# Last attention head reordered, seven-row expert turns spread apart, and the fourth output tile finished by VectorE inside the last turn

## What was changed

In the last head the scores of the second query block come before the turned mLSTM output, which goes to another bank, and VectorE's steps are put in another order; the first low parts of the output projection's operands, which GpSimd made once the attention was normed, are made by VectorE ahead of its last attention step, and ScalarE makes the second pair of high parts instead of GpSimd. In the expert stage turns 18, 21, 24 and 27 have seven gathered rows, turn 30 has five and turn 31 three, so the unrolled turns begin at 18. In turn 31 VectorE makes the whole fourth tile (residual, gate, moments, first scaling) from SBUF, the tiles are finished in the order 3, 0, 1, 2, and the residuals and vectors load in that order. The multiplication of `acc_x` by the gate moves into the turn, and tile 0's residual product on TensorE goes from the second group to the fourth.

```diff
-LAST = {NS - 4: range(168, 175), NS - 3: range(175, 182), NS - 2: range(182, 189), NS - 1: range(189, 192)}
-assert min(LAST) * ROWS == 168 and NS * ROWS == 192
+SEVEN = (18, 21, 24, 27)
+LAST = {}
+for _s in range(min(SEVEN), NS):
+    _p = _s * ROWS + sum(_s > v for v in SEVEN) - (_s == NS - 1)
+    LAST[_s] = range(_p, min(_p + ROWS + (_s in SEVEN) - (_s == NS - 2), NS * ROWS))
+assert LAST[NS - 1][0] % ROWS == SUPER - 1 and LAST[NS - 1][-1] == NS * ROWS - 1
...
-        MIX_EARLY, LOW_EARLY = 3, 1
+        MIX_EARLY, MIX_WHOLE = 2, 3
         s_mixl = sem("mixer_output_low")
         KEPT = 12
 
-        def mix_low(pool, u):
+        def mix_low(dve, u):
             ks = slice(u * OUK, (u + 1) * OUK)
-            pool.wait_ge(s_mh, u + 1)
-            pool.tensor_tensor(mixL[:, ks, :], mixT[:, ks, :], mixH[:, ks, :].bitcast(f32), ALU.subtract)
-            pool.drain()
-
-        def out_low(pool, c, u):
-            pool.wait_ge(s_oh, OUNITS * c + u + 1)
-            pool.sem_inc(s_passed)
-            pool.tensor_tensor(oL[:, u % 4, :, :], oR[:, u % 4, :, :], oH[:, u % 4, :, :].bitcast(f32), ALU.subtract).then_inc(s_ol, 1)
+            dve.wait_ge(s_mh, u + 1)
+            dve.tensor_tensor(mixL[:, ks, :], mixT[:, ks, :], mixH[:, ks, :].bitcast(f32), ALU.subtract).then_inc(s_mixl, 1)
+
+        def out_low(eng, c, u):
+            eng.wait_ge(s_oh, OUNITS * c + u + 1)
+            eng.tensor_tensor(oL[:, u % 4, :, :], oR[:, u % 4, :, :], oH[:, u % 4, :, :].bitcast(f32), ALU.subtract).then_inc(s_ol, 1)
...
+        def mix_high(eng, u):
+            ks = slice(u * OUK, (u + 1) * OUK)
+            eng.activation(mixH[:, ks, :], mixT[:, ks, :], ACT.Copy).then_inc(s_mh, 1)
+
+        def out_high(eng, c, u):
+            eng.wait_ge(s_o[u % 4], 16 * (2 * c + u // 4) + 16)
+            eng.activation(oH[:, u % 4, :, :], oR[:, u % 4, :, :], ACT.Copy).then_inc(s_oh, 1)
...
                     def last_stage_b(h):
-                        rot(h); scores(h, 0); m5(h); scores(h, 1)
-                        turn(h, 0); scores(h, 2); pv(h, 0); turn(h, 1); scores(h, 3); pv(h, 1)
+                        rot(h); scores(h, 0); scores(h, 1); m5(h)
+                        scores(h, 2); turn(h, 0); pv(h, 0); scores(h, 3); turn(h, 1); pv(h, 1)
                         turn(h, 2); pv(h, 2); turn(h, 3); pv(h, 3)
                         outT(h)
...
                     def last_stage_b(h):
-                        exps(h, 0); exps(h, 1); keep_wt(h, 0)
+                        exps(h, 0); exps(h, 1)
                         store(h, 0, ml_stored)
-                        exps(h, 2); keep_wt(h, 1); exps(h, 3); keep_wt(h, 2); keep_wt(h, 3)
+                        keep_wt(h, 0); exps(h, 2); keep_wt(h, 1); exps(h, 3); keep_wt(h, 2); keep_wt(h, 3)
+                        act.wait_ge(s_mix[0], 32)
+                        act.wait_ge(s_mh, 1)
+                        act.wait_ge(s_oh, 1)
+                        mix_high(act, 1); out_high(act, 0, 1)
...
                     stage(H - 1, False)
                     pool.wait_ge(s_mix[0], 32)
                     pool.sem_inc(s_passed)
-                    for u in range(MIX_EARLY):
-                        ks = slice(u * OUK, (u + 1) * OUK)
-                        pool.tensor_copy(mixH[:, ks, :], mixT[:, ks, :]).then_inc(s_mh, 1)
-                        pool.wait_ge(s_o[u], 16)
-                        pool.sem_inc(s_passed)
-                        pool.tensor_copy(oH[:, u, :, :], oR[:, u, :, :]).then_inc(s_oh, 1)
+                    pool.tensor_copy(mixH[:, 0:OUK, :], mixT[:, 0:OUK, :]).then_inc(s_mh, 1)
+                    pool.wait_ge(s_o[0], 16)
+                    pool.sem_inc(s_passed)
+                    pool.tensor_copy(oH[:, 0, :, :], oR[:, 0, :, :]).then_inc(s_oh, 1)
                     pool.wait_ge(dve_an, H)
                     pool.sem_inc(s_passed)
-                    for u in range(LOW_EARLY):
-                        mix_low(pool, u)
-                        out_low(pool, 0, u)
...
                         maxima(h, 0)
-                        ml_out(h)
-                        weights(h, 0); maxima(h, 1)
-                        weights(h, 1); maxima(h, 2); keep_att(h, 0)
-                        weights(h, 2); maxima(h, 3); keep_att(h, 1)
-                        weights(h, 3); keep_att(h, 2); keep_att(h, 3)
+                        ml_normed(h); maxima(h, 1); ml_kept(h)
+                        weights(h, 0); maxima(h, 2)
+                        weights(h, 1); keep_att(h, 0); maxima(h, 3)
+                        weights(h, 2); keep_att(h, 1)
+                        weights(h, 3); keep_att(h, 2)
+                        mix_low(dve, 0)
+                        out_low(dve, 0, 0)
+                        keep_att(h, 3)
                         att_norm(h)
...
-            TB = [(0, 1, 6, 7), (2, 3, 4, 5)]
+            HALVES = [slice(0, D // 2), slice(D // 2, D)]
+            TB = {0: (0, 1, 6, 7), 1: (2, 3, 4, 5), 2: (0, 1, 6, 7)}
+            ORDER = (LT - 1, 0, 1, 2)
...
-                        sp.dma_start(xb[:, t, :], x1_dram[t * P:(t + 1) * P, :]).then_inc(s_back[min(t, 1)], 16)
+                        sp.dma_start(xb[:, t, :], x1_dram[t * P:(t + 1) * P, :]).then_inc(s_back[(1, 2, 2, 0)[t]], 16)
 
                     def end_loads(i):
                         if i == 0:
                             sp.dma_start(g2row[:], vec_dram[3:4, :].partition_broadcast(P)).then_inc(s_back[0], 16)
+                            residual(LT - 1)
+                        else:
                             residual(0)
-                        else:
                             for j in range(2):
                                 sp.dma_start(ln2[:, j, :], lnv[2 + j:3 + j, :].partition_broadcast(P)).then_inc(s_back[1], 16)
-                            for t in range(1, LT):
+                            for t in range(1, LT - 1):
                                 residual(t)
...
                     for r in range(4):
-                        out_part(NS - 1, r, 0); out_part(NS - 1, r, 1)
-                        if r == 1:
+                        out_part(NS - 1, r, 0)
+                        if r == 3:
                             pe.wait_ge(s_diag, 1)
                             x_part(0)
-                        elif r > 1:
-                            pe.wait_ge(s_diag, KT + 1)
-                            pe.wait_ge(s_add, KT * (NS - 1) + 4 + 4 * (r - 1))
-                            dense_part(0, range(4 * r - 8, 4 * r - 4))
+                        out_part(NS - 1, r, 1)
+                    pe.wait_ge(s_diag, KT + 1)
                     pe.wait_ge(s_add, KT * (NS - 1) + 4 + 12)
-                    dense_part(0, range(8, 12))
+                    dense_part(0, range(12))
                     pe.wait_ge(s_add, KT * NS + 4)
                     dense_part(0, range(12, KT)).then_inc(s_tp, 1)
                     x_part(1)
                     dense_part(1).then_inc(s_tp, 1)
-                    pe.wait_ge(s_z, LT + 1)
+                    pe.wait_ge(s_z, LT + 2)
                     x_part(2)
                     dense_part(2)
                     pe.wait_ge(s_add, KT * NS + 4 + 1)
                     rows_part(2, picks[:], acc_x).then_inc(s_tp, 1)
-                    pe.wait_ge(s_z, LT + 2)
-                    x_part(3)
-                    rows_part(3, ident, acc_r).then_inc(s_tp, 1)
...
+                        if not more:
+                            v_high(act, s, 2); v_high(act, s, 3)
+                            act.wait_ge(s_pa, SUPER * NS)
+                            act.activation(eyeA[:], ident, ACT.Copy, scale=ALPHA).then_inc(s_diag, 1)
+                            weigh(0)
+                            v_high(act, s, 4); v_high(act, s, 5)
+                            weigh(1)
+                            v_high(act, s, 6); v_high(act, s, 7)
+                            weigh(2)
+                            for k in range(KT):
+                                act.activation(diag[:, k, :], ident, ACT.Copy, scale=g2c[:, k:k + 1]).then_inc(s_diag, 1)
+                            return
...
+                    def last_tile_sum():
+                        t = ORDER[0]
+                        dve.wait_ge(s_back[0], 16 * 2)
+                        dve.tensor_tensor(acc_r[:], acc_r[:], g2row[:], ALU.mult)
+                        dve.drain()
+                        dve.scalar_tensor_tensor(xb[:, t, :], xb[:, t, :], ALPHA, acc_r[:], ALU.mult, ALU.add)
+                        dve.drain()
+
+                    def tile_moments(n):
+                        t = ORDER[n]
+                        if n:
+                            dve.wait_ge(s_tp, n)
+                        for c in range(4):
+                            dve.bn_stats(yst6[:, t, c, :], PS[:, TB[t][c], :] if n else xb[:, t, chunk[c]])
+                        dve.drain()
+                        dve.bn_aggr(ymv2[:, t, :], yst6[:, t, :, :].rearrange("p a b -> p (a b)"))
```

(162 more changed lines are left out.)

21 lines of the change are left out of this document (4 added, 17 removed).

## What the kernel has to compute

```python
y, yc = token_mixer(modulate(x, sh1, sc1), modulate(xc, csh1, csc1), lp, ...)   # 8 + 8 heads, concat, @ w_out
x = layer_norm(DEEPNORM_ALPHA * x + g1 * y, lp['ln1_g'], lp['ln1_b'])
x = layer_norm(DEEPNORM_ALPHA * x + g2 * peer_ffn(modulate(x, sh2, sc2), lp), lp['ln2_g'], lp['ln2_b'])
...
# peer_ffn, for each block of tokens; eb: the 128 chosen experts of each token, gb: their gates
act = jnp.einsum('td,ted->te', xb, u_tab[eb]).astype(jnp.float32)
act = jax.nn.gelu(act, approximate=False) * gb
return jnp.einsum('te,ted->td', act.astype(xb.dtype), v_tab[eb])
```

## The kernel as it stood

| | |
|---|---|
| median of 3 runs | 3601.18 us (3599.3 to 3605.26) |
| profiled execution, time and span | 3601.46 us, 3599.7 us |
| busy: PE, DVE, ACT, POOL | 3472.4, 2836.7, 1188.2, 1148.1 us |
| one `row` on VectorE (L2236, 128x2048) | 2346 ns |
| one `dot` on VectorE (L2226, 128x2048) | 2.20 to 2.28 us |
| one `v_low` (L1340), one `u_low` (L1320) | 1219 ns, 2286 ns |
| output projection's first product | at 1169.81 us |

### Profiler output for the unedited kernel

The page is one execution under the profiler, slowest core; times in us unless marked ns, Lnnn a source line. Parts: engine busy times, 40 slices in busy tenths (PEclk is TensorE's granted clock), DMA queues, the critical chain, the costliest instruction groups (busy, mean ns, idle before and its releaser), DMA issues.

```text
span 3599.7 us, 58759 instructions
## 1 busy us (share of the span) xinstructions
PE 3472.4 (96%) x20872; PEld 3084.9 (86%) x20872; DVE 2836.7 (79%) x3745; ACT 1188.2 (33%) x1917; POOL 1148.1 (32%) x995
## 2 busy tenths in 40 slices
PE   7999999999997999997899999999999999999996
PEld 3688888888886886456799999999999999999995
DVE  2565666665675515989799999999999999999997
ACT  1223322322332212117633333333333333333331
POOL 1344444444442444121122222222222222222331
PEclk8999999999998999999999999999999999999998
DMA  9444344334433532315899999999999999999995
GB/s 377 181 141 137 121 138 140 129 122 146 140 126 129 212 124 105 105 70 161 287 377 398 376 397 379 377 399 377 395 380 376 399 377 395 380 376 399 384 389 223
DMA packets 233661, 957.86 MB, mean 266 GB/s; under 512 B 23050, under 2 KB 64618, under 8 KB 158210
## 3 DMA queue, kind: packets, MB, share of 16 engines
q1 hardware_dynamic: 171730, 541.78, 40.9%
q0 software_dynamic: 55296, 402.68, 27.1%
q10 hardware_dynamic: 6576, 12.65, 1.1%
HBM read 918.06 MB, written 33.65 MB: 264 GB/s over the span
## 4 chain that ended last, share of the span: by engine, by line
PE 46%; DVE 4%; issue 0%; DVEq 0%; ACT 0%; ACTq 0%
PE PS L2049 8%; PE PS L2050 8%; PE PS L2048 8%; PE PS L1349 8%; PE PS L1348 8%; PE PS L1347 8%; DVE Ub L2226 1%; DVE acc_r L2236 1%; DVE VL L1340 1%; DVE UL L1320 0%; DVE acc_x L2236 0%; DVE acc_d L2221 0%; DVE xb L2326 0%; DVE st L2311 0%; PE PS L2071 0%
## 5 line engine op out<-in xcount | busy, mean ns | idle before, releaser
L2049 PE MATMUL PS<-AL,VH 128*128 128x320 f32 x2048 | 636.7, 311 | 0.0
L1348 PE MATMUL PS<-xl,UH 128*128 128x320 f32 x2016 | 622.9, 309 | 0.0
L1349 PE MATMUL PS<-xh,UL 128*128 128x320 f32 x2016 | 622.8, 309 | 0.0
L1347 PE MATMUL PS<-xh,UH 128*128 128x320 f32 x2016 | 622.3, 309 | 0.0
L424 PE MATMUL PS<-hH,WH 128*128 128x512 f32 (+1 forms) x1312 | 478.9, 365 | 2.3 <-POOL WL L881 1.3
L425 PE MATMUL PS<-hL,WH 128*128 128x512 f32 (+1 forms) x1312 | 461.1, 351 | 0.0
L426 PE MATMUL PS<-hH,WL 128*128 128x512 f32 (+1 forms) x1312 | 460.8, 351 | 0.0
L2001 POOL DMA_INDIRECT Vb<-peer_v,stage x192 | 213.0, 1109 | 684.2 <-DVE acc_r L2236 382.5
L2001 POOL DMA_INDIRECT Ub<-peer_u,stage x192 | 240.6, 1253 | 589.9 <-DVE Ub L2226 554.4
L2049 PEld LDWEIGHTS PS<-AL,VH 128*128 128x128 f32 x2048 | 386.3, 189 | 0.2 <-issue 0.2
L1347 PEld LDWEIGHTS PS<-xh,UH 128*128 128x128 f32 x2016 | 378.4, 188 | 0.0
(11 more groups left out here) (345 smaller groups left out, 6998.7 us busy)
## 6 DMA issues: line engine op xcount, KB each, us to landing
VR<-peer_vt SPq DMA_DIRECT2D x256, 512.0 KB
UR<-peer_ut SPq DMA_DIRECT2D x126, 1024.0 KB
AW<-wada SPq DMA_DIRECT2D x128, 512.0 KB, 3.4
WR<-wseq SPq DMA_DIRECT2D x224, 256.0 KB, 2.7
wr<-wmod SPq DMA_DIRECT2D x32, 1024.0 KB, 10.2
gates_dram<-GS SPq DMA_DIRECT2D x10, 2048.0 KB, 8.9
GB<-gates_dram SPq DMA_DIRECT2D x31, 640.0 KB
oR<-wout SPq DMA_DIRECT2D x32, 512.0 KB, 3.8
```

What stands on the lines that cost most here:

```text
L1347: pe.matmul(dst, high[:, j % 2, k, :], xh[:, k, :], start=(k == 0), stop=False)
L1348: pe.matmul(dst, high[:, j % 2, k, :], xl[:, k, :], start=False, stop=False)
L1349: last = pe.matmul(dst, low[:, j % 2, k, :], xh[:, k, :], start=False, stop=(k == KT - 1))
L2049: pe.matmul(low, VH[:, slot, j, cols], AL[:, :, b, :], start=False, stop=False)
```

## On the chip

Change in run time: -0.68%.

The change takes the kernel from 3600.24 us to 3576.74 us (medians; ratio 0.9932, 95% interval 0.9915 to 0.9949), about 24 us faster. Two of the ten executions of the kernel with only the last head changed took 4819.65 and 16623.65 us, at granted clocks of 0.67 and 0.20; its median counts them, the ratio from which its gain is taken does not.

A forecast was written before the change was run, and what follows sets the result against it. The prediction took TensorE to set the pace through most of the dense expert loop and VectorE alone to bound the end. Gains of 12 + 7 + 4 = 23 us took 3601 to 3578 us, range 3568 to 3592.

The forecast's parts named there:

- 12 in the turns with seven rows: Expert loop: spreading the seven-row turns removes about 12 us of TensorE's waits for VectorE's additions.
- 7 at the end: End of the kernel: of 13 us removed from VectorE's tail, 7 us stay as gain.
- 4 in the last head: Last head: 4 us from a shorter wait of the first output product, partly for GpSimd's low parts, and earlier scores.
- the spare time of two six-row turns: Turns behind a seven-row turn: some 2 us spare in each of two six-row turns should repay it.
- the debt of one seven-row turn: Expert loop: a seven-row turn asks VectorE for about 62 us against a 59 us stretch.
- a stretch of 59 us: Dense expert loop: TensorE is busy throughout the 59 us, while VectorE works 57.30 us.
- 13 us leave the end: End, VectorE alone: a tile and the two gated sums, 12.96 us, move into the last turn.
- 6 come back: Given back at the end: last turn becomes VectorE's, adding 3 to 5 us, and TensorE is 2 to 4 us late.
- VectorE's 15 us of added work: Last turn: a tile and gated sums, 12.96 us, plus the residual's scaling, 2.3 us; it does not all fit.
- TensorE being late with tile 2: End: TensorE must feed tile 2 without the pause of the gated sums, so is 2 to 4 us late.
- 4.9 us of wait ahead of the output projection: Last head: TensorE's first output product waits 4.9 us, partly for GpSimd's low parts, which VectorE now makes.

## Looking back

### Why the total was right while its parts were not

The prediction summed three gains to 23 us: 12 in the turns with seven rows, 7 at the end, 4 in the last head. The measured 24 us are made of other amounts: about 9 in the last head (timed alone 9.0 us, interval 5.0 to 12.6), about 7 to 10 at the end (7.2 us, 3.6 to 10.4; 9.8 in the trace), and about 4 to 5 in the seven-row turns (5.0 us, 1.4 to 8.3; 3.9 in the trace). The main causes are thus the last head's shorter chain and the fourth tile that VectorE makes inside the last turn. The term of the seven-row turns was too large, the last head's too small, and by the trace the end's too; they made up for each other, so that the forecast of 3578 us met 3576.74 by luck.

The two profiled executions differ by 27.3 us, and by their rows the change accounts for some 20 of them at like clocks: 6.5 in the last head, 3.9 in turns 18 to 30 and 9.8 behind the last addition, less 0.3 to 0.9 by which the last turn grew. The rest lies ahead of the last head (1.9 us) or goes with a better granted clock of TensorE in the last head (3.5 us) and in the last turn (about 2 us); whether the change has a part in that is open.

**The seven-row turns: the step that failed.** The prediction said that TensorE's 12.6 us of waits behind three seven-row turns in sequence would go, since the spare time of two six-row turns repays the debt of one seven-row turn. The spread alone brought 5.0 us: the 12.6 us went, and 7.5 us of new waits came up, 1.9 behind each of the four. What failed is the size of the debt and who can repay it.

The prediction took a stretch of 59 us for a turn; a turn is 56.1 us, VectorE works 54.0 of it, and 58.6 with a seventh row. That slip matters little, as the debt would be 2.4 us by these numbers and 3 us by the prediction's. But VectorE starts the turn behind a seven-row turn 5.3 us late (61.40 us against 56.14). Its rows in turn 18 of the kernel after show why (start, us, and in brackets the idle time ahead and what ended it):

```profile
2798.21 2.29 DVE L1338 TENSOR_TENSOR UL<-UR,UH 128x2048 fp32r<-128x2048 f32 x1 [1.46 <-ACT UH L1333]
...
2815.90 0.49 DVE L2199 TENSOR_TENSOR GB<-PS,GB 128x320 f32<-128x320 f32 x1 [0.52 <-ACT PS L1374]
...
2821.74 2.28 DVE L2244 SCALAR_TENSOR_TENSOR Ub<-Ub,mixT 128x2048 f32<-128x2048 f32 x1
...
2824.75 2.35 DVE L2254 SCALAR_TENSOR_TENSOR acc_r<-Vb,coef,acc_r 128x2048 f32<-128x2048 f32 x1 [0.71 <-ACT coef L2144]
...
2829.29 1.48 DVE L2239 TENSOR_TENSOR acc_d<-PS,acc_d 128x1280 f32<-128x1280 f32 x1
```

VectorE's spare time of a turn is two waits for ScalarE, 1.46 and 0.52 us here and 0.68 and 1.31 us in the ordinary turn ahead. The seventh row stands behind both, with only two low parts (`v_low`) after it in the turn, so none of that spare time takes it up: its dot, a new wait of 0.71 us for its coefficient from ScalarE, and its weighted sum push the next additions back by their full 5.3 us (2821.74 to 2827.02). TensorE then waits 1.9 us in the next turn. VectorE gets back to its place in the two turns behind, which it runs in 53.97 and 55.45 us, but TensorE, which is busy in all of an ordinary turn, has no spare time to make up what it lost.

So the price falls due at each seven-row turn and does not depend on whether two or three six-row turns follow: the turns of one cycle, 61.40, 53.97 and 55.45 us, are 2.4 us above three ordinary ones, the first as much as the last, and with three six-row turns behind each instead of two the waits were 8.9 us, no less. What the spread does gain is that three neighbours cost 5.3, 3.1 and 3.1 us, 11.5 in all, while four that stand alone cost 9.7, and that VectorE enters the last turn 2.2 us ahead through the five-row turn. A seventh row placed ahead of VectorE's waits was not tried.

**The end: right in kind, mis-sized.** The prediction had 13 us leave the end (a tile and both gated sums) and 6 come back, from a last turn that VectorE's 15 us of added work would lengthen and from TensorE being late with tile 2. Behind the last addition 42.5 us became 32.7, 9.8 less. Two things kept it below 13. The gate product of `acc_x` did not leave: it is written at the end of the last turn, but it and the fourth tile's last scaling still run behind the last addition, 4.7 us (3539.62 to 3544.31), where the old end had a wait of 2.25 us. And the second of the three remaining tiles took 8.64 us instead of 7.85, with 0.36 us of waiting for TensorE in place of the predicted 2 to 4.

VectorE's work in the last turn rose by 9.2 us (23.46 to 32.63), not 15, and hardly lengthened it: the turn took 34.5 us at a granted clock of 0.90, and 33.7 to 34.3 us in four traces of kernels with the old last turn, at 0.89 and 0.90, so it grew by 0.3 to 0.9 us and not by 3 to 5 (the 36.3 us in the trace of before are at 0.81). TensorE waited 6.4 us for VectorE's third additions in it, but the old turn had a wait too, of 3.6 to 5.0 us for ScalarE. With the changed end alone, behind seven-row turns in sequence, the last turn took 35.9 us, some 2 us more than the old one, which brings the trace's 9.8 us near the timed 7.2.

**The last head: right in direction, less than half in size.** The prediction saw 4.9 us of wait ahead of the output projection, partly for GpSimd's low parts, and counted 4 us with the earlier scores. From the normed attention output to the first product it went from 6.3 to 3.65 us in every run in which VectorE made the first low parts, 2.6 us. The chain of scores, maxima, exponentials and weights ahead of it went from 37.2 to 33.1 us by the new order alone, 4.1 us, at about the same granted clock of TensorE (0.82 and 0.79 of full speed). The rest, up to 3.5 us, goes with the clock: the same steps took 29.8 us with 0.94 granted in the kernel after, and 33.35 us with 0.80 in a run that has the same last head and seven-row turns four apart, where the same twelve products took 2.93 us instead of 1.60. So at like clocks the change is worth about 6.5 us here (43.5 to 37.0 us at 0.82 and 0.80), and the profiled execution after got 10.0 with the better clock; the timed 9.0 us hold both. Whether the new order makes that clock more likely is open: three traces with the old order had 0.82, 0.82 and 0.86, five with the new one 0.94 three times, 0.80 and 0.79. The prediction priced the wait in front of the product and hardly the chain in front of the wait.

The Trainium skill, in "TensorE: Matmul & The Clock Gate" (Part 1: The HAM clock gate), says that TensorE has a slow and a fast clock, 1.2 and 2.4 GHz, and that the number of slow products differs from run to run of the same kernel. The two runs of the same head above agree: mean granted clocks of 0.94 and 0.80.

### What to carry to other kernels

Price the lateness of a helper engine where it first reaches the engine that sets the pace: here TensorE had no spare time, so its 1.9 us of waiting behind each seven-row turn stayed lost, with two lighter turns behind it as with three. Look where in the turn the helper's spare time lies: spare time that is a wait for another engine, ahead of the added work, does not take that work up. Work moved from the end into an earlier stage is nearly free as far as the engine has gaps there (9.2 us of it lengthened the last turn by less than 1 us), and its gaps are read in that stage (24 of 37 us busy), not from the page's share. When a total comes out right, time the parts one by one before believing the account, and compare the granted clock of a short latency-bound stretch before giving its difference to a change.

### What the runs showed that was not expected

The same last head, with the same instructions, took 29.6 and 29.8 us in two runs and 33.35 us in a third, with mean granted clocks of 0.94, 0.94 and 0.80: TensorE's busy time in it was 17.8, 17.8 and 21.6 us, so that in this stretch, in which TensorE works in short bursts, about 3.5 us go with the clock.

In the kernel with only the order of the last head's steps changed, VectorE's scaling of the weights took 1.46 us instead of 0.61 beside two casts of GpSimd, and the next step 1.63 instead of 1.02. The Trainium skill, in "SBUF — State Buffer" (Who interferes with whom), says that the two engines share a pair of ports, which only one of them holds at a time: VectorE's two-port operations, and those with two inputs from SBUF, contend for it with a GpSimd operation that reads SBUF, and the later one waits. These rows fit that: the two steps were 0.85 and 0.61 us longer beside the casts, though no row shows the waiting itself.
